# Reordering ScalarE, VectorE and load work at the start, in the piece runs and in the tail of a split feed-forward layer

## The edit

Four things move; no arithmetic is added or taken away.

- Start: the rounding and low parts of blocks FF1 + 2 and FF1 + 3 and the second `cross_out` and `fold` go ahead of the sums and split of pair 0 and of group 0. The copy of tile 5 goes behind `pair_h(1)` into the first period. The eight squares of the residual rows (`x_squares`), which were spread over the first piece run, stand together between `pair_h(1)` and that copy; their sum on VectorE moves from period 4 to period 0.
- Piece runs: VectorE makes the low part of the first block after two of the last four bank sums, not after all four.
- Tail: the copies of tiles 60 to 63 follow the rounding of blocks 5, 8, 12 and 15 of the last 24 blocks (before 4, 6, 9 and 13); `pair_h(30)` follows block 10 (before 8); `fold_pair(30)` follows low block 9 (before 7), `fold_pair(31)` low block 15 (before 13).
- Loads: the 1 MB group for group j + 2 is issued right after the low products of every group j; before, every fourth one was issued in the middle of the piece run.

```diff
@@ -1480,8 +1480,8 @@
 
                 n, b = next_blocks(j), BESIDE[j][0] is not None
                 p = {0: 2, 1: 3, 2: None, 3: 4}[j] if j < 4 else j + 1 if j % 4 else None
-                if j in (1, 2, 3) or j % 4:
-                    tile_copy(BESIDE[j - 1][1])
+                if j < 4 or j % 4:
+                    tile_copy(BESIDE[j - 1][1] if j else 5)
                 if b:
                     round_block(n[2])
                 if j + 1 < GROUPS:
@@ -1509,34 +1509,35 @@
                 pair_h(4 * e + 5)
                 for b in range(3, 8):
                     round_block(g + b)
-                    if e == 0 and b < 7:
-                        x_squares(b - 3)
 
             cross_out(("f1", 0, 0))
+            round_block(FF1 + 2)
+            round_block(FF1 + 3)
+            cross_out(("f1", 0, 1))
+            split_h(0, 0)
             pair_h(0)
-            round_block(FF1 + 2)
-            cross_out(("f1", 0, 1))
-            round_block(FF1 + 3)
-            for part_no in range(3):
-                split_h(0, part_no)
+            split_h(0, 1)
+            split_h(0, 2)
+            round_block(FF1 + 4)
             tile_copy(4)
-            round_block(FF1 + 4)
             round_block(FF1 + 5)
-            tile_copy(5)
             pair_h(1)
+            for c in range(4):
+                x_squares(c)
             for j in range(GROUPS):
                 g = ff_period(j)
                 if j % 4 == 3:
                     piece_run(j // 4, g)
             g = BLOCKS - 24
-            copies = {4: 60, 6: 61, 9: 62, 13: 63}
-            for b in range(2, 16):
-                round_block(g + b)
-                if b in copies:
-                    tile_copy(copies[b])
-                if b == 8:
+            for b, task in enumerate((None, None, None, None, None, 60, None, None, 61, 30, None, None, 62, None, None, 63)):
+                if b >= 2:
+                    round_block(g + b)
+                if task in (60, 61, 62, 63):
+                    tile_copy(task)
+                if task == 63:
+                    pair_h(31)
+                if b == 10:
                     pair_h(30)
-            pair_h(31)
             for b in range(16, 24):
                 round_block(g + b)
                 if b in (18, 19):
@@ -2205,9 +2206,10 @@
             def piece_run(e, g):
 
                 p = 4 * e + 5
-                sums_out(e, OUTS[3:7])
+                sums_out(e, OUTS[3:5])
+                low_block(g)
+                sums_out(e, OUTS[5:7])
                 fold_pair(p)
-                low_block(g)
                 low_block(g + 1)
                 if p < 4 * RUNS:
                     pair_sums(p)
@@ -2223,12 +2225,12 @@
             fold(("f1", 0, 0))
             dve.wait_ge(folded, flip_no(by["f1", 0, 0]) + 1)
             relu_of(0, cross)
+            low_block(FF1 + 2)
+            low_block(FF1 + 3)
+            fold(("f1", 0, 1))
             pair_sums(0)
+            pair_l(0)
             group_sums(0)
-            low_block(FF1 + 2)
-            pair_l(0)
-            fold(("f1", 0, 1))
-            low_block(FF1 + 3)
             for part_no in range(3):
                 split_l(0, part_no)
             low_block(FF1 + 4)
@@ -2240,7 +2242,7 @@
 
             for j in range(GROUPS):
                 g = ff_period(j)
-                if j == 4:
+                if j == 0:
                     dve.wait_ge(sq_ready, 16 + 2 * NC)
                     link(dve.tensor_reduce(nt, ssq[:, :, 0:4], AXX, ALU.add))
                     link(dve.tensor_scalar(var, nt, 1.0 / D, RMS_EPS, ALU.mult, ALU.add))
@@ -2252,12 +2254,11 @@
                 low_block(g + b)
                 if b == 3:
                     mix_sums()
-                if b == 7:
+                if b == 9:
                     fold_pair(30)
-                if b == 8:
+                if b == 10:
                     pair_l(30)
-                if b == 13:
-                    fold_pair(31)
+            fold_pair(31)
             pair_l(31)
             low_block(g + 16)
             low_block(g + 17)
@@ -2338,10 +2339,8 @@
                 if g in (FF1 + 1, FF1 + 3):
                     load_group((g - FF1) // 2)
             for kind, *at in FF_ORDER:
-                if kind == "low" and at[0] % 4 < 3 and at[0] + 2 < GROUPS:
+                if kind == "low" and at[0] + 2 < GROUPS:
                     load_group(at[0] + 2)
-                if kind == "piece" and at[1:] == [2, 3] and 4 * at[0] + 5 < GROUPS:
-                    load_group(4 * at[0] + 5)
                 if kind in ("tile", "piece"):
                     blocks = by["g1", at[0]].blocks if kind == "tile" else by["f2", at[0], at[1]].blocks[at[2]:at[2] + 1]
                     for g in blocks:
```

## The program it belongs to

```python
D_FF = 4 * D_MODEL            # 8192
f = rms_norm(h, g_ffn_pre[l])
f = jnp.square(jax.nn.relu(f @ w_ff1[l])) @ w_ff2[l]
h = h + rms_norm(f, g_ffn_post[l])
```

## Where the time went without the edit

| what | before |
|---|---|
| median of 3 runs | 2160.31 us (2159.01 to 2163.74) |
| time of the profiled execution | 2159.01 us |
| its span | 2156.8 us |
| TensorE (PE) busy | 2116.5 us, 98% |
| TensorE weight loads (PEld) busy | 1826.3 us, 85% |
| VectorE (DVE) busy | 1557.9 us, 72% |
| ScalarE (ACT) busy | 1128.6 us, 52% |
| mean DMA rate | 183 GB/s |

### Profiler output for the unedited kernel

How to read it: one execution, slowest core, us unless ns; L and a number is a source line. 1 busy time by engine, 2 the same in 40 slices (tenths; PEclk the granted TensorE clock), 3 DMA queues, 4 the chain that set the end, 5 groups by cost and what they waited for, 6 DMA issues and landing times. The chain is left out here.

```text
span 2156.8 us, 29669 instructions
## 1 busy us (share of the span) xinstructions
PE 2116.5 (98%) x11518; PEld 1826.3 (85%) x11518; DVE 1557.9 (72%) x2319; ACT 1128.6 (52%) x1534; POOL 161.1 (7%) x81
## 2 busy tenths in 40 slices
PE   8999999999999999999999999999999999999996
PEld 7888888888988888888888888888788888888885
DVE  5545568775576558876578668769897888988765
ACT  4454564554464555555465455646554554555443
POOL 0000000000000000000007873000000000000000
PEclk9999999999999999999999999999999999999998
DMA  8666545655666555655656655547667666666564
GB/s 283 195 186 192 165 134 171 184 177 183 194 196 194 166 157 161 173 174 169 193 176 205 186 172 155 195 135 213 183 188 211 190 187 193 191 200 188 174 194 148
DMA packets 379307, 395.20 MB, mean 183 GB/s; under 512 B 20848, under 2 KB 314352, under 8 KB 378400
## 3 DMA queue, kind: packets, MB, share of 16 engines
q1 hardware_dynamic: 377376, 383.21, 59.6%
q0 software_dynamic: 1792, 10.10, 1.2%
HBM read 391.16 MB, written 2.10 MB: 182 GB/s over the span
## 5 line engine op out<-in xcount | busy, mean ns | idle before, releaser
L1144 ACT ACTIVATE high<-raw 128x1024 fp32r<-128x1024 f32 (+2 forms) x676 | 702.4, 1044 | 662.1 <-DMA raw<-in_w_ff 222.7
L545 DVE TENSOR_TENSOR low<-raw,high 128x1024 fp32r<-128x1024 f32 (+2 forms) x424 | 506.1, 1199 | 333.6 <-ACT high L1144 330.1
L775 PE MATMUL acc<-xhl,high 128*128 128x512 f32 x2238 | 537.3, 391 | 0.0
L775 PEld LDWEIGHTS acc<-xhl,high 128*128 128x128 f32 x2238 | 411.1, 189 | 79.6 <-issue 0.7
L792 PE MATMUL acc<-xhl,low 128*128 128x256 f32 x2240 | 313.0, 288 | 1.3 <-DVE xhl L2057 0.7
L792 PEld LDWEIGHTS acc<-xhl,low 128*128 128x128 f32 x2240 | 292.0, 191 | 12.5 <-DVE xhl L2057 1.1
L545 DVE TENSOR_TENSOR raw_r<-raw,high 128x1024 fp32r<-128x1024 f32 x192 | 231.0, 1221 | 69.7 <-ACT high L1144 69.6
L835 PE MATMUL obank<-xhl,high 128*128 128x512 f32 x944 | 235.6, 392 | 0.3 <-ACT tcopy L1465 0.2
L835 PEld LDWEIGHTS obank<-xhl,high 128*128 128x128 f32 x944 | 173.1, 188 | 35.8 <-ACT tcopy L1465 2.6
L779 PE MATMUL acc<-high,yhl 128*128 128x512 f32 (+1 forms) x524 | 181.0, 358 | 2.2 <-DVE work L1983 1.6
L780 PE MATMUL acc<-high,yhl 128*128 128x512 f32 (+1 forms) x524 | 179.8, 356 | 0.0
(11 more groups left out here) (306 smaller groups left out, 2606.6 us busy)
## 6 DMA issues: line engine op xcount, KB each, us to landing
raw<-in_w_in SPq DMA_DIRECT2D x328, 512.0 KB, 3.7
raw<-in_w_ff SPq DMA_DIRECT2D x200, 512.0 KB, 4.1
raw<-in_w_out SPq DMA_DIRECT2D x91, 512.0 KB, 4.3
bset<-in_w_ff SPq DMA_DIRECT2D x56, 512.0 KB, 6.8
raw<-in_w_mem_kv SPq DMA_DIRECT2D x32, 512.0 KB, 5.1
raw<-in_w_in SPq DMA_DIRECT2D x16, 256.0 KB, 2.7
raw<-in_w_out SPq DMA_DIRECT2D x10, 256.0 KB, 2.8
x_nat<-in_mem SPq DMA_DIRECT2D x4, 512.0 KB, 7.6
```

The costliest lines, as they stand in the source:

```text
L545: eng.tensor_tensor(out, part(raw, g), part(high, g).bitcast(F32), ALU.subtract).then_inc(ready, 1)
L775: ins = pe.matmul(acc[:, 2 * (c.acc % 2) + s, :], wh[:, t, at], vhl, start=first, stop=last)
L1144: act.activation(part(high, g), part(raw, g), ACT.Copy).then_inc(high_ready, 1)
```

## Timing with the edit

Change in run time: +0.97%.

The changed kernel took 2182.74 us (median of 4 runs, 2180.12 to 2183.85) beside 2160.6 us of the kernel before: ratio 1.0097, 95% interval 1.0082 to 1.0112, some 22 us slower. The forecast was 2172 us with a range that ended at 2180.

The account below looks back on a forecast made before the run. TensorE was taken as the limit in the feed-forward part, so only its pauses count: 14.4 + 1.5 - 2.5 + 6.5 - 5.9 - 2 = +12 us, giving 2172 us, range 2164 to 2180.

Parts of the forecast that it names:

- The forecast of the start: Start of the feed-forward part: group 0 starts 3.4 us later, tile 6 14.4 us late, plus 1.5 us of lower clock.
- The slow clock behind its pause: Start, behind the 11 us pause ahead of tile 6: lower granted clock costs another 1.5 us.
- recovered backlog: Start: VectorE's backlog of the first periods clears during the pause, giving 2.5 us back.
- The tail: Last blocks: 3.4 us at tile 63, 1.1 us at tiles 61 and 62, 2 us behind the last copy; together 6.5 us.
- the term of the piece runs: Piece runs: issuing the mid-run group load earlier saves 5.9 us, the earlier low part about 2 us.
- The way to the other side: Tile 6's wait mostly hidden, runs gain 8 us or more as DMA smooths, ending near 2154 us; chance of faster 0.05.

## Looking back

### Why the direction was right and the size wrong

**The main cause of the 22 us is the new order at the start.** TensorE is the limit in the feed-forward part. In the profiles it fell 15.3 us further behind the kernel before between 1460 and 1480 us (in the kernel before), and won back 2.3 us by 1560 us. With the start alone put back the kernel took 1.0046 times the time of before, against 1.0097 with the whole change (11 of some 21 us), and nothing was lost there. Two things make it up. The copy of tile 5, which tile 6 waits for, stood on ScalarE behind the split of pair 1 and eight squares: with only the squares put back in the first piece run the start lost 8.5 us instead of 15.3 us. And the sums and splits of pair 0 and group 0 stood behind the low parts of two blocks that were rounded only at 1462 and 1464 us, as their data landed.

**The forecast of the start held: 15.9 us forecast, 15.3 us measured.** It had TensorE wait for the late high split of group 0 and then for the copy of tile 5, and both waits came. Two of its sizes were off, and nearly cancelled. The first product of tile 6 began 12.9 us late instead of 14.4 us, for the most part since the squares with their reads took 6.1 us, not 7. The slow clock behind its pause then cost 2.4 us instead of 1.5 us. A second slow stretch, behind the pause of 3.3 us ahead of group 0, was not foreseen; its 1.7 us cost nothing further, because TensorE had to wait for the copy of tile 5 in any case. The 2.5 us of recovered backlog came as 2.3 us.

**The tail came out at 6.4 us where 6.5 us were forecast, and that agreement is in part luck.** The forecast had 4.5 us for tiles 61, 62 and 63, held up by copies behind later blocks, and 2 us for the last copy, fold, relu and split behind the last awaited block. Both waits came, and near their sizes: tile 63 fell 4.3 us further behind, with pauses of 0.8, 0.9 and 3.4 us ahead of the three tiles, and the last pause was 4.9 us against 2.8 us in the kernel with the tail alone put back. Two things that the forecast didn't have nearly cancelled: the slow clock behind tile 63's pause cost 2.9 us, and in the one profile of the kernel before the last awaited load took 8.15 us to land instead of 4.8 us, so that its last pause was 6.2 us. Five other kernels with the same changed tail lost 1.9 to 4.2 us there, by how much of the slow clock they had. With the tail alone put back the ratio was 1.0073 instead of 1.0097, some 5 us less.

**The step that failed is the term of the piece runs: 7.9 us saved were forecast, 2.8 us were lost.** A piece run is the stretch of eight one-block products after every fourth group. This miss of 10.7 us is most of the 12 us between the forecast of +12 us and the 24.2 us by which the two profiles differ at the end. The forecast took 5.9 us for the group load moved out of the middle of the run and 2 us for the earlier low part, and added them. Each alone does save time. With the early loads and VectorE's old order the stretch from 1560 to 2060 us got 4.2 us shorter; with the late loads and the new order it got 1.7 us shorter. Together it got 2.3 to 5.2 us longer, in four kernels. The early load puts 1 MB in front of the first blocks of the run: the block behind it landed 5.0 to 7.0 us after its issue, where it took 3.7 to 3.8 us with the load put back. In the new order VectorE waits for exactly that block (2.14 us idle in the second of the five piece runs), while two bank sums (finished products added to their running sums) and a fold, whose inputs are ready, stand behind it. So the next low part comes late, and the spacings of TensorE's weight loads there, summed over five runs, went from 2.6 us to 8.8 us (1.1 us would be no pause at all). With VectorE's old order and the same late landings they were 1.9 us. The old pauses at the sixth low part did go, from 5.7 us to 1.1 us, as forecast. This account rests on the traces: in the times of the whole kernel, the changed kernel and the one with VectorE's old order differ by 4.5 us, with intervals that overlap.

That VectorE doesn't pass the waiting low part agrees with the Trainium skill, page "TensorE: Matmul & The Clock Gate", section "Architectural detail: the array is 16× 32×32, not 1× 128×128", which says that ScalarE and VectorE work through their queues strictly in order. The trace shows it: the ready sums start at 1719.89 us, after the low part of 1718.75 us.

**A term was missing: 1.9 us in the last pieces.** Behind 2125 us the changed kernel lost another 1.9 us, with weight loads at the slow clock behind a pause of 2.7 us (four took 1.61 us instead of 0.88 us); the kernel before paused 2.3 us at the same place, and its loads behind that were not slow. With the loads alone put back the pause was again 2.7 us and 1.7 us were lost; the five other kernels paused 2.4 to 2.5 us and lost 0.0 to 0.1 us. Why the pause is longer in two of them stays open.

**The way to the other side didn't come about.** It supposed that tile 6's wait would be mostly hidden and that the runs would gain 8 us or more; the pause was 8.4 us and in the open, and the runs lost 2.8 us.

### What to carry to other kernels

Effects of two moves must not be added where one changes when data lands and the other makes an in-order engine wait for that data: cost the pair together, at the block that lands late. On an engine that works in order, put a wait for a load behind all work that is ready, and a release that TensorE waits for (here a copy out of its only bank) ahead of work that nobody awaits, such as the squares. Where TensorE never pauses, a few microseconds on ScalarE ahead of such a release are lost one for one (the squares took 6.1 us, and tile 6's pause was 8.4 us with them and 2.3 us without them), and the slow clock behind the pause can add to them.

### What the runs showed of the hardware that was not expected

The slow clock was the larger surprise. These are stretches of the kernel before and of the kernel after (the columns are the stretch, its length, then busy time and instructions of PE, PEld, DVE, ACT and POOL, the granted clock, DMA share, GB/s):

```profile
1470.00:1485.00 15.00, 15.00 (x83) 13.07 (x82) 14.72 (x24) 10.91 (x12) 0.00 (x0) 1.00 0.56 155
```

```profile
1470.00:1500.00 30.00, 19.08 (x80) 15.51 (x78) 24.62 (x32) 20.43 (x32) 0.00 (x0) 0.77 0.29 76
```

The granted clock of 0.77 is a mix of the full level (2.4 GHz) and half of it (1.2 GHz). Already a pause of 3.3 us (1474.20 us) was followed by matmuls at half the rate: pairs of weight loads took 0.76 us, where 0.41 us is usual. So was one of 2.4 us in a piece run, where this row stands at 1725.75 us:

```profile
1725.75 0.76 PEld L911 LDWEIGHTS tb<-high,hidden 128*128 128x128 f32 x2
```

In the other piece runs of this profile pauses of 0.6 to 1.9 us had no slow loads behind them. By the shift a slow stretch cost between 1.4 us (in the last pieces) and 2.9 us (behind tile 63's pause in the tail). The length of the pause alone doesn't tell whether loads are slow: the pause ahead of tile 63 was 3.1 us both with the start put back and with the loads and VectorE's order put back, and some 0.1 us was lost behind it, while with the loads alone put back it was 3.1 us too and 1.7 us were lost. What sets the difference stays open.
